# The opening stage of a diffusion trunk: products by rows of HT, and x's second block directly behind the first

## What was changed

The order of TensorE, ScalarE, VectorE and of both DMA queues is rewritten for the first layer's opening; the arithmetic is the same. x is loaded in quarters of two rows for each block with a semaphore for each, PRM is cut in two and its second part comes behind x, the weights of tiles 0 and 1 are issued between the second and the third quarter of ADA0, the third block of x waits for the third quarter (the second, before), and the taps wait for all of x. TensorE does the two rows' products of block 0 for tiles 0 and 1 behind each modulation quarter, in four banks held open. Squares of rows 1, 3, 5, 7 of blocks 1 and 2 go to VectorE.

```diff
+        FIRST = [(0, 0), (1, 0), (0, 1), (1, 1), (2, 0), (2, 1), (0, 2), (1, 2), (3, 0), (3, 1), (2, 2), (3, 2)]
...
@@ TensorE @@
+            def first_products(cts, kt, bi):
+
+                t0, n = BLKS[bi]
+                q.wait_ge(act_done, ("ht", 0, bi, kt))
+                for ct in cts:
+                    for w_, name in ((0, "a"), (1, "b")):
+                        pa = claim((name, 0, ct, bi), ring=ab_ring(0, name, ct, bi)) if kt == 0 else ps[banks.where[(name, 0, ct, bi)]]
+                        q.wait_ge(ab_in(0, ct), ("ab", 0, ct))
+                        product = e.matmul(pa[:, :n], lhsT=ab_weights(0, ct, w_)[:, kt, :], rhs=HT[:, kt, t0:t0 + n], start=(kt == 0), stop=(kt == 7))
...
             rms_sums(0, 0)
+            for k in range(4):
+                if k >= 2:
+                    for kt in range(4 * k - 8, 4 * k - 4):
+                        rms_sum(0, kt, 1)
+                for kt in (2 * k, 2 * k + 1):
+                    mod_group(0, 8 + kt)
+                    mod_group(0, kt)
+                for kt in (2 * k, 2 * k + 1):
+                    first_products((0, 1), kt, 0)
             for kt in range(8):
-                if kt == 4:
-                    rms_sums(0, 1)
-                mod_group(0, 8 + kt)
-                mod_group(0, kt)
+                first_products((0, 1), kt, 1)
+            for ct, bi in FIRST[4:]:
+                conv_ab(0, ct, bi)
+                if (ct, bi) == (2, 0):
+                    rms_sums(0, 2)
...
@@ ScalarE @@
-            rms_block(0, 0)
-            rms_block(0, 1)
             for kt in range(8):
+                rms_square(0, kt, 0)
+            rms_rs(0, 0)
+            for kt in range(8):
+                if kt in (4, 6):
+                    rms_square(0, kt - 4 if kt == 4 else 4, 1)
+                    rms_square(0, kt - 2 if kt == 4 else 6, 1)
                 rms_ht(0, kt, 0)
+            rms_rs(0, 1)
+            for kt in range(8):
+                rms_ht(0, kt, 1)
+            conv_sigmoid(0, 0, 0)
+            conv_sigmoid(0, 1, 0)
+            conv_sigmoid(0, 0, 1)
+            conv_sigmoid(0, 1, 1)
+            for kt in range(0, 8, 2):
+                rms_square(0, kt, 2)
+            rms_rs(0, 2)
+            for kt in range(8):
+                rms_ht(0, kt, 2)
+            for ct, bi in FIRST[4:]:
+                conv_sigmoid(0, ct, bi)
...
@@ VectorE @@
             for kt in range(8):
+                if kt in (4, 6):
+                    first_square(1, kt - 3 if kt == 4 else 5)
+                    first_square(1, kt - 1 if kt == 4 else 7)
                 mod_add(0, 8 + kt)
                 first_scale(kt)
                 mod_add(0, kt)
                 rms_scale(0, kt, 0)
...
@@ GpSimd's queue @@
             for k in range(4):
+                if k == 2:
+                    conv_wab(0, 0, 0)
+                    conv_wab(0, 0, 1)
                 for o in (8 + 2 * k, 2 * k):
                     e.dma_start(out=ADA0[:, o:o + 2], in_=adaw_d[0, o:o + 2].rearrange("o p x -> p o x")).then_inc(*ada0_in[k].mark("w"))
...
+                if l == 0:
+                    q.wait_ge(x_in[2][3], "x")
+                for k, (a, b) in enumerate(((0, 4), (4, 16))):
+                    e.dma_start(out=TAPS[:, a * 320:b * 320], in_=cdw_d[j, :, a * 320:b * 320], max_dma_last_dim=4096).then_inc(*taps_in[k].mark(l))
...
@@ SyncE's queue @@
+            e.dma_start(out=PRM[:, 0:cut], in_=prm_d[:, 0:cut]).then_inc(*prm_in[0].mark("prm"))
             for bi, (t0, n) in enumerate(BLKS):
                 if bi == 2:
-                    q.wait_ge(ada0_in[1], "w")
-                e.dma_start(out=XT[:, :, t0:t0 + n], in_=xT_d[:, 8 * t0:8 * (t0 + n)].rearrange("p (k t) -> p k t", k=8)).then_inc(*x_in[bi].mark("x"))
+                    q.wait_ge(ada0_in[2], "w")
+                for k in range(4):
+                    at = xT_d[:, 8 * t0 + 2 * k * n:8 * t0 + (2 * k + 2) * n].rearrange("p (k t) -> p k t", k=2)
+                    e.dma_start(out=XT[:, 2 * k:2 * k + 2, t0:t0 + n], in_=at).then_inc(*x_in[bi][k].mark("x"))
+            e.dma_start(out=PRM[:, cut:], in_=prm_d[:, cut:]).then_inc(*prm_in[1].mark("prm"))
```

More of the change, by code:

```diff
@@ L336, in build_program @@
         pool_done = Count(nc, "pool_done")
-        prm_in = Count(nc, "prm_in", 16)
+        prm_in = [Count(nc, f"prm_in{k}", 16) for k in range(2)]
         cond_in = Count(nc, "cond_in", 16)
-        x_in = [Count(nc, f"x_in{k}", 16) for k in range(3)]
+        x_in = [[Count(nc, f"x_in{b}{k}", 16) for k in range(4)] for b in BI]
         ada0_in = [Count(nc, f"ada0_in{k}", 16) for k in range(4)]
@@ L348, in build_program @@
         wo_in = [Count(nc, f"wo_in{k}", 16) for k in range(2)]
-        taps_in = Count(nc, "taps_in", 16)
+        taps_in = [Count(nc, f"taps_in{k}", 16) for k in range(2)]
         u8_in = [Count(nc, f"u8_in{k}", 16) for k in range(2)]
@@ L355, in build_program @@
         y_out = [Count(nc, f"y_out{k}", 16) for k in range(4)]
-        counts = [pe_done, act_done, dve_done, pool_done, prm_in, cond_in, *wo_in, wo3_in, *wx_in, *wg_in, *cwo_in, rope_in, taps_in, *u8_in, *c_in,
-                  *x_in, *ada0_in, *wa_in, *wb_in, *ada_in, *ext_in, *st_out[0], *st_out[1], *y_out]
+        counts = [pe_done, act_done, dve_done, pool_done, *prm_in, cond_in, *wo_in, wo3_in, *wx_in, *wg_in, *cwo_in, rope_in, *taps_in, *u8_in, *c_in,
+                  *x_in[0], *x_in[1], *x_in[2], *ada0_in, *wa_in, *wb_in, *ada_in, *ext_in, *st_out[0], *st_out[1], *y_out]
         banks = Banks()
@@ L367, in build_program, with ab_order, ab_ring, square_by @@
         SUMS = [(bi, ct) for cts in (range(12), range(12, 16)) for bi in BI for ct in cts]
-        AB = PAIR0 + [(ct, bi) for ct in range(2, 16) for bi in BI]
+        FIRST = [(0, 0), (1, 0), (0, 1), (1, 1), (2, 0), (2, 1), (0, 2), (1, 2), (3, 0), (3, 1), (2, 2), (3, 2)]
+        START_RING = {("a", 0, 0): (0,), ("b", 0, 0): (1,), ("a", 1, 0): (2,), ("b", 1, 0): (3,), ("a", 0, 1): (6,), ("b", 0, 1): (7,), ("a", 1, 1): (4,), ("b", 1, 1): (5,)}
+        def ab_order(l):
+            return FIRST + [(ct, bi) for ct in range(4, 16) for bi in BI] if l == 0 else PAIR0 + [(ct, bi) for ct in range(2, 16) for bi in BI]
+        def ab_ring(l, name, ct, bi):
+            return START_RING.get((name, ct, bi), CONV) if l == 0 else CONV
+        def square_by(l, kt, bi):
+            return dve_done if l == 0 and bi > 0 and kt % 2 else act_done
         def sq_done(l, i):
@@ L430, in mod_group @@
             def mod_group(l, ot):
-                pm = claim(("mod", l, ot), ring=ALL if l == 2 and ot < 16 else CONV if l or ot >= 16 else TAIL)
+                pm = claim(("mod", l, ot), ring=ALL if l == 2 and ot < 16 else CONV if l or ot >= 16 else (6, 7))
                 if (l, ot // 16) == (0, 0):
@@ L451, in rms_sum @@
                 q.wait_ge(pool_done, "ones")
-                q.wait_ge(act_done, ("sq", l, bi, kt))
+                q.wait_ge(square_by(l, kt, bi), ("sq", l, bi, kt))
                 e.matmul(pst[:, :n], lhsT=ONESD[:], rhs=squares(l)[kt % 4][:, :n], start=(kt == 0), stop=(kt == 7)).then_inc(*pe_done.mark(("sqmm", l, bi, kt)))
@@ L461, in conv_half @@
                 name = ("a", "b")[w_]
-                pa = claim((name, l, ct, bi), ring=CONV)
+                pa = claim((name, l, ct, bi), ring=ab_ring(l, name, ct, bi))
                 q.wait_ge(ab_in(l, ct), ("ab", l, ct))
@@ L472, in conv_ab @@
                 conv_half(l, ct, bi, 1)
+            def first_products(cts, kt, bi):
[6 more added lines that the diff above has]
+                        product = e.matmul(pa[:, :n], lhsT=ab_weights(0, ct, w_)[:, kt, :], rhs=HT[:, kt, t0:t0 + n], start=(kt == 0), stop=(kt == 7))
+                        if kt == 7:
+                            product.then_inc(*pe_done.mark((name, 0, ct, bi)))
             def conv_dw(l, ct):
@@ L501, in conv_layer @@
             def conv_layer(l):
[L502 to L505, removed]
+                if l > 0:
+                    for ct, bi in PAIR0[2:]:
+                        conv_ab(l, ct, bi)
                 for pr in range(8):
-                    if pr + 1 < 8:
+                    if pr + 1 < 8 and (l, pr) != (0, 0):
                         for k in range(2):
@@ L726, in rms_square @@
                 if l == 0:
-                    q.wait_ge(x_in[bi], "x")
+                    q.wait_ge(x_in[bi][kt // 2], "x")
                 else:
@@ L762, in rms_ht @@
                 e.activation(out=to, in_=of, func=AF.Identity, bias=sh, scale=1.0).then_inc(*act_done.mark(("ht", l, bi, kt)))
[L764 to L767, removed]
             def conv_sigmoid(l, ct, bi):
                 n = BLKS[bi][1]
-                i = AB.index((ct, bi))
+                i = ab_order(l).index((ct, bi))
                 q.wait_ge(pe_done, ("b", l, ct, bi))
@@ L776, in conv_sigmoid @@
                 if i >= 2:
-                    q.wait_ge(dve_done, ("free", ("a", l) + AB[i - 2]))
```

(76 more changed lines are left out.)

## The computation

```python
sh, sc, gt = split(silu(cond) @ ada_w[0] + ada_b[0], 3)
h = rms_norm(x, norm_g[0]) * (1.0 + sc) + sh          # rms over 1024 channels
a, b, g = split(h @ conv_w_in[0], 3)                  # 1024 -> 3 x 2048
u = a * sigmoid(b)
u = depthwise_conv(u, dw, width=31) + dw_b            # then layer norm, gate, conv_w_out
```

## Baseline

| | |
|---|---|
| time, median of 3 runs | 1608.66 us (1607.92 to 1609.25) |
| the profiled execution's own time | 1605.87 us |
| its span, slowest core (1) | 1604.3 us (cores 1598.4 to 1604.3) |
| TensorE busy, whole span | 1497.2 us, 93% |
| TensorE busy in 20 to 30, 30 to 40, 40 to 50, 50 to 60 us | 3.02, 2.89, 3.62, 3.44 us |
| TensorE busy in 60 to 70, 70 to 80, 80 to 90, 90 to 100 us | 8.75, 8.06, 9.89, 10.00 us |
| granted clock in 50 to 60, 60 to 70 us; elsewhere to 160 us | 0.64, 0.85; 1.00 |
| mean busy share of the 16 DMA engines in 10 to 70 us | 1.04 to 1.07 |
| ScalarE's squares of block 0, of block 1 | 26.20 to 30.47 us, 45.46 to 49.73 us |
| modulation groups, first half, second half | 31.00 to 32.89 us, 50.11 to 51.84 us |
| TensorE's first product of HT | 58.41 us |

### Its profile

One profiled execution on the slowest core, in us unless ns is written; L12 is line 12 of the kernel. 1 busy time (PEld: TensorE's weight loads), 2 busy tenths in 40 slices (PEclk: granted clock), 3 DMA queues, 4 the chain that ended last, 5 costly groups with the idle time before them and its releaser, 6 DMA issues.

```text
span 1604.3 us, 29457 instructions; the slowest of 8 cores (1598.4 to 1604.3 us)
## 1 busy us (share of the span) xinstructions
PE 1497.2 (93%) x9624; PEld 828.8 (52%) x9624; DVE 950.2 (59%) x1834; ACT 857.9 (53%) x1775; POOL 171.3 (11%) x287
## 2 busy tenths in 40 slices
PE   1599999999999999998979999999999999999995
PEld 0266666445554545544536666644564454454552
DVE  1354443975746675765775444387564657666586
ACT  2723336755755737356474333576475574554754
POOL 4011212100000000001111211030000000000000
PEclk9899999999999999999999999999999999999998
DMA  9768895915056561635845798592324636165243
GB/s 201 137 119 145 154 170 95 166 27 96 24 110 141 111 151 26 158 82 134 158 71 105 126 173 153 109 154 47 59 71 78 172 64 162 39 150 114 80 93 132
DMA packets 131524, 182.69 MB, mean 114 GB/s; under 512 B 11952, under 2 KB 59056, under 8 KB 131120
## 3 DMA queue, kind: packets, MB, share of 16 engines
q0 software_dynamic: 59968, 94.91, 39.6%
q1 hardware_dynamic: 71408, 85.89, 18.2%
HBM read 206.18 MB, written 47.19 MB: 158 GB/s over the span
## 4 chain that ended last, share of the span: by engine, by line
PE 81%; DVE 7%; DMA 5%; ACT 4%; issue 3%; DVEq 0%; SPq 0%; ACTq 0%
PE ps L467 15%; PE ps L580 13%; PE ps L559 8%; PE ps L571 7%; PE ps L656 6%; PE ps L483 5%; PE ps L548 4%; PE ps L631 3%; DMA XT<-xT 3%; PE ps L468 2%; PE ps L657 2%; PE ps L581 2%; PE ps L617 2%; PE ps L616 2%; DMA st<-FST 1%
## 5 line engine op out<-in xcount | busy, mean ns | idle before, releaser
L580 PE MATMUL ps<-WB,HT 128*128 128x512 bf16 x1120 | 267.8, 379 | 12.2 <-DVE AR L1287 7.5
L467 PE MATMUL ps<-HT,WA 128*128 128x512 bf16 (+1 forms) x1176 | 241.2, 347 | 8.5 <-ACT HT L762 8.5
L1168 DVE SCALAR_TENSOR_TENSOR XT<-ps,MOD,XT 128x512 f32<-128x512 f32 (+1 forms) x240 | 151.4, 657 | 92.7 <-PE ps L561 48.7
L580 PEld LDWEIGHTS ps<-WB,HT 128*128 128x128 bf16 x1120 | 108.2, 98 | 144.0 <-issue 17.3
L1123 DVE TENSOR_TENSOR WB<-ps,FST 128x512 bf16<-128x512 f32 (+1 forms) x96 | 57.6, 602 | 190.0 <-ACT FST L778 187.8
L467 PEld LDWEIGHTS ps<-HT,WA 128*128 128x128 bf16 x1176 | 113.7, 98 | 107.2 <-issue 13.3
L778 ACT ACTIVATE FST<-ps 128x512 f32<-128x512 f32 (+1 forms) x96 | 50.4, 526 | 211.4 <-PE ps L468 202.4
L559 PE MATMUL ps<-AR 128*128 128x512 bf16 (+1 forms) x720 | 137.6, 343 | 6.0 <-DVE TFS L1248 3.4
L571 PE MATMUL ps<-HT,WA 128*128 128x512 bf16 (+1 forms) x672 | 135.5, 344 | 1.7 <-DVE AR L1287 1.7
L559 PEld LDWEIGHTS ps<-AR 128*128 128x128 bf16 x720 | 69.9, 98 | 65.6 <-issue 7.6
L958 ACT ACTIVATE AR<-FST,PRM 128x1024 bf16<-128x1024 f32 x64 | 72.9, 1158 | 52.6 <-DVE FST L1323 51.9
(11 more groups left out here) (233 smaller groups left out, 2775.8 us busy)
## 6 DMA issues: line engine op xcount, KB each, us to landing
st<-FST SPq DMA_DIRECT2D x160, 256.0 KB, 3.1
WA<-cwin POOLq DMA_DIRECT2D x68, 256.0 KB, 6.8
WB<-rwvg POOLq DMA_DIRECT2D x16, 1024.0 KB, 13.6
AR<-WB SPq DMA_DIRECT2D x128, 90.0 KB, 8.5
ADA<-adaw POOLq DMA_DIRECT2D x32, 256.0 KB, 7.9
FST<-adaw POOLq DMA_DIRECT2D x32, 256.0 KB, 7.6
AR<-cwout POOLq DMA_DIRECT2D x16, 512.0 KB, 31.4
WA<-rwqk POOLq DMA_DIRECT2D x32, 256.0 KB, 5.8
```

Source lines behind the costliest of these rows:

```text
L467: e.matmul(pa[:, :n], lhsT=w[:, kt, :], rhs=HT[:, kt, t0:t0 + n], start=(kt == 0), stop=False)
L580: e.matmul(pv[:], lhsT=HT[:, kt, t * 128:(t + 1) * 128], rhs=wv[:, kt, :], start=(kt == 0), stop=False)
L1168: e.scalar_tensor_tensor(out=XT[:, ft, t0:t0 + n], in0=pbank(key)[:, :n], scalar=MODS[l][:, 16 + ft, cond_of(bi):cond_of(bi) + 1], in1=XT[ ...
```

## A guess before measuring

TensorE was taken to lack data until 101 us, then the last modulation quarter (53.5 us) to bound it; block 1 ending near 65, plus 20.9, 2.4 and 3 us, puts the first depthwise product near 91, 10 us earlier: 1599 us, range 1594 to 1604.5.

## Measured

About level: a run takes 0.37% more time than it did.

The changed kernel takes 1614.16 us (median of 10 executions) beside 1608.55 us of the kernel before: ratio 1.0037, 95% interval 1.0027 to 1.0048, slower by 5.6 us. Some executions of every kernel are disturbed and far longer (up to 1882.8 us); the medians here count them, the ratios leave them out. The profiled execution's slowest core spans 1612.7 us (all cores: 1605.6 to 1612.7), before 1604.3 (1598.4 to 1604.3).

A forecast was written before the change was run, and what follows sets the result against it.

The forecast's parts named there:

- the lead: Opening on TensorE: products by rows run ahead of before; block 1's end near 65 us against 78, first depthwise product 10 us earlier.
- Up to 101 us TensorE lacks data, and behind it nearly everything keeps its distance: Opening: TensorE is short of data, not speed; afterwards it stays busy, so nearly all of 10 us gained reaches the end.
- The last modulation quarter bounds the first products, and lands near 53.5 us, by 6.55 us of all engines per cast MB and 3.65 per other MB: Opening loads: the last quarter, 1 MB of weights later, bounds block 0's products; loads take about 51 us from 2.4 us.
- Rows 6 and 7 of block 0 follow near 57 us: Opening: the last two rows of block 0 come near 57 us, after the last modulation quarter lands near 53.5.
- the way to a slower kernel, at 1613 us: Opening: products between quarters delay modulation groups, quarters land late, opening ends after 101 us; 1613 us, chance of slower 0.04.
- Block 1's products end near 65 us: Opening: block 1's 6.9 us of products for tiles 0 and 1 end near 65 us, where before they ended at 78.
- Then 20.9 us of products, 2.4 of sums and 3 us for the third block's rows: After block 1's products: these three pieces of TensorE time, then the first depthwise product near 91 us, 10 us earlier.

## Afterwards

### Why the prediction was wrong

It forecast 1599 us (1594 to 1604.5), faster by some 10 us; the kernel became slower by 5.6 us (1614.16 beside 1608.55, ratio 1.0037, 1.0027 to 1.0048). Two things are in this: a wait that the sum did not contain, which makes the slowdown, and a gain that was forecast too large.

**The main cause.** VectorE executes in order, and the change put its wait for the second part of the parameters (with two casts for the depthwise bands, first needed some 37 us later) between block 0's and block 1's scaling, while the load of that part moved behind all of x. In the forecast's sum this wait stood at nothing. On the slowest core VectorE stood for 6.51 us until 64.70 us, and TensorE for 5.50 us, at the very place where the lead should have been cashed. With the wait and the casts alone moved to just ahead of their first use, the kernel took 1608.17 us beside 1608.14 of the kernel before (0.9997, 0.9986 to 1.0007), and the first depthwise product started 6.6 us earlier on the mean of the cores. With the parameters alone loaded whole ahead of x and the wait left in its place, it took 1608.51 beside 1606.53 (1.0011, 1.0001 to 1.0021). So the first removes all of the slowdown within its interval. The second removes most of it; the 0.1% that is left fits the 0.39 MB that x now waits for, an estimate of 0.39 x 3.65 = 1.4 us by the other loads' cost per MB.

**The steps, one by one.**

- *Up to 101 us TensorE lacks data, and behind it nearly everything keeps its distance.* The second half is right: on the mean of the cores the delay is 6.0 us at the first depthwise product, 6.1 near 171 us and 6.8 at the end. The first half holds up to 80 us in the kernel before; from 80 to 100 us TensorE was busy for 19.9 of 20 us there.
- *The last modulation quarter bounds the first products, and lands near 53.5 us, by 6.55 us of all engines per cast MB and 3.65 per other MB.* The landing is right: issued at 8.9 us, at most 44.6 us on the way, 53.5. That nothing later bounds them was wrong: the chain of waits in the changed kernel goes through the parameters' second part, which landed at 64.61 us.
- *Rows 6 and 7 of block 0 follow near 57 us.* These rows of HT were there at 57.7 and 59.0 us and their products done at 61.3, some 4 us later than counted. The groups that use the quarter began at 55.11, because TensorE was still at the products of the quarter before (until 53.8) and four sums; that products between the quarters hold back the modulation was named as the way to a slower kernel, at 1613 us, and it cost 1.6 us. That the measured 1614.16 us lies near this 1613 is luck: the cause was another. Then the eight products took 3.41 us where 1.7 had been counted.
- *Block 1's products end near 65 us.* This is the step that failed. It counted 6.9 us of products from about 58 on, with nothing for the wait that VectorE had to pass first. They ran from 66.80 to 76.3. Of these 11.3 us of delay the wait made some 4.3: with it moved they ran from 63.43 to 72.0 (slowest core of each kernel). The other 7 us were not in the sum either: the root of block 1 came late, as ScalarE does it behind block 0's last row (sums done at 56.5, the logarithm begun at 60.12), and the granted clock was 0.68 of full speed from 60 to 70 us.
- *Then 20.9 us of products, 2.4 of sums and 3 us for the third block's rows.* The 3 us were right (3.03 us on the slowest core), but two consequences were missing. Behind that wait four products of 256 columns took 5.3 us instead of 3.5. And the depthwise product then waited 0.87 to 2.32 us by core for its input, which SyncE's queue shuffles into place; on that path the third block's product of a tile comes first, and those for tiles 0 and 1 were done at 93.1 us. In the kernel before they were done at 83.8 us, 17 us ahead of the depthwise product, so the shuffle was hidden. With the wait moved and the third block's squares and sums made earlier the kernel took 1605.62 us beside 1608.14 (0.9981, 0.9969 to 0.9994), and the first depthwise product started 2.9 us earlier than with the wait moved alone. So part of the lead that the products by rows gain is given back by the third block. (The times of these two kernels, 1605.62 and 1608.17 us, have ratios whose intervals overlap.)

**Rival causes.** That the megabyte of weights between the quarters holds up the modulation was tried by loading it behind them, on top of the wait moved: 1609.16 us beside 1606.53 (1.0016, 1.0006 to 1.0026), no better, since TensorE then waited for those weights until 59.05 us. x's third block came earlier in that kernel too, so the price of the weights alone is not shown. Of the ten microseconds that were forecast, some 2.5 to 3 were found with the wait moved and the third block early. For the rest the traces show where time lies (products behind sums, the root behind row 7, a low clock, the shuffle), but no run took these apart, and their shares stay open.

### What to carry to other kernels

When a load is moved back in its queue, look at every in-order engine for the place of the wait on it, not only at the work that uses the data: a wait stops all that is written behind it. Put such a wait, and small set-up work behind it, just ahead of its first real use. When work is brought forward on the bottleneck engine, follow the chain of the last-arriving block too, through squares, sums, root, rows and shuffle, as it can then set the end.

### What the runs showed of the hardware

A small transfer can be slow: 0.39 MB of parameters took 14.52 us from issue (50.09 us) to landing, against 0.39 x 3.65 = 1.4 us as its share of the 16 engines (an estimate from the kernel before's cost per MB). It stood behind 1 MB of x on its own queue, issued 0.8 to 2.5 us earlier, and beside casts of weights on the other; the engines' busy share was 1.03 to 1.06 from 50 to 60 us and 0.57 from 60 to 65.

Issuing can itself stop: of twelve issues of x on SyncE's queue (median 0.72 us in the changed kernel) one took 11.4 us, as the profile gives it. It cost nothing here, since the next one waited for a quarter that landed later. The kernel before, with three issues of x of up to four times the size, had none above 0.58 us.

Half clock comes back after short waits, but not always. Behind 3.03 us of idle time the four products of the third block took 0.92, 1.49, 1.70 and 1.14 us in the changed kernel on its slowest core, and more than 0.93 in some of the four on seven of its eight cores. With the third block early they took 0.92 to 0.93 each behind 1.30 to 1.31 us, on all cores. But behind 3.03 us they took 0.92 to 0.93 each as well, on the slowest core of the kernel with the weights of tiles 0 and 1 loaded behind the modulation quarters. And the first 80 depthwise products took 7.43 us behind 2.42 us of idle time on the slowest core of the kernel with the third block early, but 5.83 behind 2.39 us on the slowest core of the kernel with only VectorE's wait moved.
